# Conformer layer on eight cores: FFN1's block weight sums moved from VectorE into accumulating DMAs, with low weight parts on VectorE and products chained in PSUM

**Trace summary.** The page is one execution under the profiler, slowest core; times in us unless marked ns, Lnnn a source line. Parts: engine busy times, 40 slices in busy tenths (PEclk is TensorE's granted clock), DMA queues, the critical chain, the costliest instruction groups (busy, mean ns, idle before and its releaser), DMA issues.

```text
span 757.4 us, 11868 instructions; the slowest of 8 cores (755.8 to 757.4 us)
## 1 busy us (share of the span) xinstructions
PE 747.6 (99%) x4414; PEld 680.4 (90%) x4414; DVE 639.3 (84%) x885; ACT 403.5 (53%) x639; POOL 304.8 (40%) x212
## 2 busy tenths in 40 slices
PE   8999999999999999999999999999999999999996
PEld 6789999999999999999999998989887777678885
DVE  4999899988989898989897688799578779799996
ACT  4544464444444434343435354552367787688885
POOL 0167987777786868686858600000000000000000
PEclk9999999999999999999999999999999999999999
DMA  8448150505040404041313286794219989999992
GB/s 243 125 148 221 48 168 1 167 1 167 1 154 14 141 29 139 29 130 40 115 53 103 93 234 226 211 298 141 72 60 298 340 296 293 293 324 319 313 330 83
DMA packets 41841, 122.29 MB, mean 161 GB/s; under 512 B 3896, under 2 KB 4024, under 8 KB 41528
## 3 DMA queue, kind: packets, MB, share of 16 engines
q1 hardware_dynamic: 38448, 111.95, 46.5%
q10 hardware_dynamic: 3336, 9.59, 4.6%
HBM read 121.00 MB, written 3.15 MB: 164 GB/s over the span
## 4 chain that ended last, share of the span: by engine, by line
PE 90%; DVE 3%; DMA 2%; issue 2%; POOL 1%; ACT 1%; SPq 0%; DVEq 0%; ACTq 0%
PE ps L659 26%; PE ps L660 26%; PE ps L661 26%; PE ps L858 2%; PE ps L715 2%; PE ps L727 2%; PE ps L930 1%; POOL f_lo L560 1%; PE ps L1011 1%; DVE w_lo L504 1%; DMA x<-x_in 1%; PE ps L1096 1%; DMA w_raw<-weights 1%; ACT w_hi L1166 1%; PE ps L988 1%
## 5 line engine op out<-in xcount | busy, mean ns | idle before, releaser
L659 PE MATMUL ps<-s_hi,f_hi 128*128 128x320 f32 x560 | 173.2, 309 | 0.0
L661 PE MATMUL ps<-s_hi,f_lo 128*128 128x320 f32 x560 | 172.8, 309 | 0.0
L660 PE MATMUL ps<-s_lo,f_hi 128*128 128x320 f32 x560 | 172.8, 309 | 0.0
L560 POOL TENSOR_TENSOR f_lo<-w_raw,f_hi 128x512 fp32r<-128x512 f32 x84 | 122.9, 1476 | 18.8 <-ACT f_hi L1175 18.7
L659 PE MATMUL ps<-hid_hi,f_hi 128*128 128x320 f32 x352 | 109.5, 311 | 0.6 <-DVE x L1766 0.3
L660 PE MATMUL ps<-hid_lo,f_hi 128*128 128x320 f32 x352 | 108.7, 309 | 0.0
L661 PE MATMUL ps<-hid_hi,f_lo 128*128 128x320 f32 x352 | 108.7, 309 | 0.0
L659 PEld LDWEIGHTS ps<-s_hi,f_hi 128*128 128x128 f32 x560 | 105.1, 188 | 0.2
L660 PEld LDWEIGHTS ps<-s_lo,f_hi 128*128 128x128 f32 x560 | 105.1, 188 | 0.1
L661 PEld LDWEIGHTS ps<-s_hi,f_lo 128*128 128x128 f32 x560 | 105.1, 188 | 0.0
L1175 ACT ACTIVATE f_hi<-w_raw 128x512 fp32r<-128x512 f32 x84 | 52.7, 630 | 84.2 <-PE ps L661 84.2
(11 more groups left out here) (232 smaller groups left out, 1476.6 us busy)
## 6 DMA issues: line engine op xcount, KB each, us to landing
w_raw<-weights SPq DMA_DIRECT2D x152, 512.0 KB, 7.0
w_wide<-weights SPq DMA_DIRECT2D x54, 512.0 KB, 10.6
x<-x_in SPq DMA_DIRECT2D x8, 320.0 KB, 8.9
bias_rows<-rel_ext ACTq DMA_DIRECT2D x1, 2560.0 KB
bias<-bias_rows ACTq DMA_DIRECT2D x8, 320.0 KB, 7.5
gates<-b_gate ACTq DMA_DIRECT2D x1, 1536.0 KB, 12.4
w_raw<-weights SPq DMA_DIRECT2D x4, 256.0 KB, 8.5
mem_tok<-mem_in ACTq DMA_DIRECT2D x1, 1024.0 KB, 8.5
```

What stands on the lines that cost most here:

```text
L560: nc.gpsimd.tensor_tensor(f_lo[:, f_slot(p), :], whole_piece(p)[0], f_hi[:, f_slot(p), :].bitcast(F32), ALU.subtract).then_inc(f_lo_done, 1)
L659: nc.tensor.matmul(dst, sh, mh, start=start, stop=False)
L660: nc.tensor.matmul(dst, sh, ml, start=False, stop=False)
L661: return nc.tensor.matmul(dst, sl, mh, start=False, stop=stop)
```

**Old kernel.**

| | before |
|---|---|
| device time, median of 3 | 759.28 us (759.05 to 776.11) |
| span of the profiled execution, slowest core | 757.4 us |
| PE busy | 747.6 us, 99% |
| DVE busy | 639.3 us, 84% |
| ACT busy | 403.5 us, 53% |
| POOL busy | 304.8 us, 40% |

**Reference program.**

```python
def rms_norm(x, g):
    xf = x.astype(jnp.float32)
    y = xf * lax.rsqrt(jnp.mean(xf * xf, axis=-1, keepdims=True) + EPS)
    return (y * g.astype(jnp.float32)).astype(x.dtype)

def swiglu_ffn(h, w_up, w_down):
    a, b = jnp.split(h @ w_up, 2, axis=-1)
    return (jax.nn.silu(a) * b) @ w_down

def reference(x, ...):            # x (1, 1024, 1024) f32, D_FF = 2816
        x = x + 0.5 * swiglu_ffn(rms_norm(x, ffn1_norm[l]), ffn1_w_up[l], ffn1_w_down[l])
        ...                       # convolution, chunked attention, memory attention, gates, w_out
        x = x + 0.5 * swiglu_ffn(rms_norm(x, ffn2_norm[l]), ffn2_w_up[l], ffn2_w_down[l])
    return rms_norm(x, final_norm)
```

**Change tried.** The 7 block products of a group take another form. Three use a plain weight block (products 0, 2 and 6). The weights of the four others are plain sums (no subtraction), made in place in `w_raw`: POOL issues DMAs that read the block to be added from HBM once more and add it (`accum_op`) to a block that has been loaded already. Block (1, 0) is summed up three times in turn, for products 1, 3 and 5; block (0, 0) once, for product 4. Each of the three accumulations onto a block already cut waits for the low part taken from its value before. Gate and value part now lie side by side in one 512 KB unit, so 7 cuts of 1,024 columns stand in for 14 pieces of 512, in four slots instead of six. All low weight parts of FFN1 are taken by VectorE; POOL keeps the hidden low parts, issued between the sums. Products 3 to 6 go on in the PSUM banks of earlier ones (`start=False`): 0, 3, 4 and 6 share one pair of banks, 1 and 5 another; ScalarE or VectorE takes the partial result out between two of a chain. The number of matmuls stays. The rows' sums on VectorE change form likewise, and the banks of the down products and of the memory transposes change.

```diff
-WEIGHT_SUMS = (((1, 0), "add", (1, 1)), ((1, 1),), ((0, 0), "add", (0, 1)), ((0, 0),),
-               ((0, 0), "add", (1, 1)), ((1, 0), "subtract", (0, 0)), ((0, 1), "subtract", (1, 1)))
-ROW_SUMS = (((0, 0),), ((1, 0), "subtract", (0, 0)), ((1, 1),), ((0, 1), "subtract", (1, 1)),
-            ((0, 0), "add", (1, 1)), ((0, 1), "add", (0, 0)), ((1, 0), "add", (1, 1)))
-FIRST = (((1, 0, 1.0), (1, 1, -1.0)), ((0, 0, 1.0),), ((0, 1, 1.0),))
-ADDED = {1: ((1, 0),), 2: ((0, 0),), 3: ((0, 1), (1, 1)), 4: ((0, 0), (1, 1)), 5: ((1, 1),), 6: ((0, 0),)}
-SUBTRACTED = (2,)
-STRASSEN = len(WEIGHT_SUMS)
-UPS = 2 * STRASSEN
-FIRSTS = 2 * len(FIRST)
-ADDS = 2 * sum(len(c) for c in ADDED.values())
-GROUP_SUMS = 2 * sum(len(w) > 1 for w in WEIGHT_SUMS)
-GROUP_PIECES = UPS + 4
+BLOCKS = ((0, 0), (1, 0), (0, 1), (1, 1))
+UPS = 7
+PLAIN_UP = {0: (0, 0), 2: (0, 1), 6: (1, 1)}
+SUMMED = {1: ((1, 0), (1, 1)), 3: ((1, 0), (0, 0)), 4: ((0, 0), (1, 0)), 5: ((1, 0), (0, 1))}
+SUM_ORDER = (1, 4, 3, 5)
+PART_BANK = (4, 6, 0, 4, 4, 6, 4)
+CHAIN_START = (0, 1, 2)
+COPIED = {0: (0, 0, 1.0), 1: (1, 1, -1.0), 3: (0, 1, 1.0), 6: (1, 0, -1.0)}
+COPIES = 2 * len(COPIED)
+ADDED = {2: (0, 0, ALU.add), 4: (1, 1, ALU.subtract), 5: (0, 1, ALU.add)}
+ADDS = 2 * len(ADDED)
+GROUP_CUTS = UPS + 2
+ROWS = 7
+ROW_PLAIN = {0: (0, 0), 2: (1, 0), 5: (1, 1)}
+ROW_SUMS = (1, 3, 4, 6)
+PAIR_OF = (0, 1, 2, 3, 0, 2, 3, 1)
...
+        f_hi_done, f_lo_done, f_used = sem("f_hi_done"), sem("f_lo_done"), sem("f_used")
+        sum_landed = {j: sem(f"sum_landed{j}") for j in SUM_ORDER}
...
+        def cut_used(p):
+            return 2 * (p + 1)
+        def part_used(g, j, part):
...
+        def block_unit(g, block):
+            return up_unit(0, g, BLOCKS.index(block))
+        def whole_cut(p):
+            kind, g, i = CUTS[p]
+            if kind == "down":
+                f = down_unit(0, g, i)
+            else:
+                f = block_unit(g, PLAIN_UP[i] if i in PLAIN_UP else SUMMED[i][0])
+            return w_raw[:, f % F_RAW, :]
+        def whole_wait(engine, p):
+            kind, g, i = CUTS[p]
+            if kind == "down":
+                f_raw_wait(engine, down_unit(0, g, i))
+            elif i in PLAIN_UP:
+                f_raw_wait(engine, block_unit(g, PLAIN_UP[i]))
+            else:
+                engine.wait_ge(sum_landed[i], 16 * g)
...
-        def cut_piece(pool, p):
-            pool.wait_ge(f_hi_done, p + 1)
-            nc.gpsimd.tensor_tensor(f_lo[:, f_slot(p), :], whole_piece(p)[0], f_hi[:, f_slot(p), :].bitcast(F32),
-                                    ALU.subtract).then_inc(f_lo_done, 1)
...
+                    last = max(j for j in range(UPS) if (PLAIN_UP[j] if j in PLAIN_UP else SUMMED[j][0]) == BLOCKS[i])
+                    sp.wait_ge(f_lo_done, cut_up(g, last) + 1)
...
-            hidden_at = {piece_up(g + 1, 1): g for g in range(1, GROUPS - 1)}
-            hidden_at[piece_down(GROUPS - 1, 0, 1)] = GROUPS - 1
-            for p in range(len(ALL_PIECES)):
-                cut_piece(pool, p)
-                if p in hidden_at:
-                    for t in (1, 0):
-                        hidden_lo(nc.gpsimd, pool, hidden_at[p], t, hid_lo_done)
+            def add_block(g, j):
+                to, block = SUMMED[j]
+                f = block_unit(g, to)
+                if j == SUM_ORDER[0]:
+                    f_raw_wait(pool, f)
+                else:
+                    before = max(i for i in range(j) if (PLAIN_UP[i] if i in PLAIN_UP else SUMMED[i][0]) == to)
+                    pool.wait_ge(f_lo_done, cut_up(g, before) + 1)
+                nc.gpsimd.dma_start(w_raw[:, f % F_RAW, :], a["weights"][block_unit(g, block)],
+                                    accum_op=ALU.add).then_inc(sum_landed[j], 16)
+            for g in range(1, GROUPS):
+                for j in SUM_ORDER:
+                    add_block(g, j)
+                    if j == SUM_ORDER[0] and g > 1:
+                        for t in range(2):
+                            hidden_lo(nc.gpsimd, pool, g - 1, t, hid_lo_done)
+            for t in range(2):
+                hidden_lo(nc.gpsimd, pool, GROUPS - 1, t, hid_lo_done)
...
             def up(g, j):
-                m, p = j // 2, piece_up(g, j)
-                if j < 4 and g >= 2:
-                    pe.wait_ge(acc_done, KT * (g - 2) + 6 + j // 2 + 1)
-                elif j < 4 and g == 1:
-                    pe.wait_ge(direct_out, j + 1)
-                elif 4 <= j < 6:
-                    pe.wait_ge(first_done, FIRSTS * (g - 1) + j - 4 + 1)
-                elif j >= 6:
-                    pe.wait_ge(add_done, add_index(g, j - 4 + 1, 0))
+                p = cut_up(g, j)
                 pe.wait_ge(f_lo_done, p + 1)
-                for k in range(KT // 2):
-                    if g == 1 and k % 2 == 0:
-                        row_lo_wait(pe, m, k // 2)
-                    mm = step(bank(j % 4)[:, 0:HN], both(f_hi, f_lo, ALL, f_slot(p), slice(k * P, (k + 1) * P)),
-                              both(s_hi, s_lo, ALL, m, k), k == 0, k == KT // 2 - 1)
-                mm.then_inc(f_used, 1)
+                for part in range(2):
+                    if j in CHAIN_START:
+                        if part == 0 and g == 1:
+                            pe.wait_ge(direct_out, (6, 8, 2)[j])
+                        elif part == 0:
+                            pe.wait_ge(acc_done, KT * (g - 2) + (5, 6, 4)[j] + 1)
+                    elif j == 6:
+                        pe.wait_ge(add_done, add_index(g, 4, part) + 1)
+                    else:
+                        pe.wait_ge(copied_done, copy_index(g, {3: 0, 4: 3, 5: 1}[j], part) + 1)
+                    for k in range(KT // 2):
+                        if g == 1 and part == 0 and k % 2 == 0:
+                            row_lo_wait(pe, j, k // 2)
+                        at_col = part * PIECE + k * P
+                        mm = step(bank(PART_BANK[j] + part)[:, 0:HN],
+                                  both(f_hi, f_lo, ALL, f_slot(p), slice(at_col, at_col + P)),
+                                  both(s_hi, s_lo, ALL, j, k), j in CHAIN_START and k == 0,
+                                  k == KT // 2 - 1, j not in CHAIN_START)
+                    mm.then_inc(f_used, 1)
...
-            def round_pieces(n):
-                for p in range(pieces_cut[0], min(n, len(ALL_PIECES))):
-                    src, q, f = whole_piece(p)
-                    if q is not None:
-                        act.wait_ge(f_sum_done, q + 1)
-                    else:
-                        f_raw_wait(act, f)
-                    if p >= F_CUT:
-                        act.wait_ge(f_used, p - F_CUT + 1)
-                    copy(f_hi[:, f_slot(p), :], src, f_hi_done)
-                pieces_cut[0] = max(pieces_cut[0], min(n, len(ALL_PIECES)))
-            def begin_results(g, j):
-                act.wait_ge(f_used, piece_up(g, j) + 1)
-                if j == 0:
-                    act.wait_ge(prod_done, 2 * g)
-                for tile, half, sign in FIRST[j // 2]:
-                    e = nc.scalar.activation(result(j % 2, tile, half), bank(j % 4)[:, 0:HN], ACT.Copy,
-                                             scale=sign)
-                e.then_inc(first_done, 1)
+            cuts_made = [0]
+            def round_cuts(n):
+                for p in range(cuts_made[0], min(n, len(CUTS))):
+                    whole_wait(act, p)
+                    if p >= CUT:
+                        act.wait_ge(f_used, cut_used(p - CUT))
+                    copy(f_hi[:, f_slot(p), :], whole_cut(p), f_hi_done)
+                cuts_made[0] = max(cuts_made[0], min(n, len(CUTS)))
+            def copy_results(g, j):
+                tile, half, sign = COPIED[j]
+                for part in range(2):
+                    act.wait_ge(f_used, part_used(g, j, part))
+                    if j < 2:
+                        act.wait_ge(prod_done, 2 * (g - 1) + tile + 1)
+                    copy(result(part, tile, half), bank(PART_BANK[j] + part)[:, 0:HN], copied_done, scale=sign)
...
             for kind, g, i in STEPS:
-                if kind == "up" and g == 1 and i >= UPS - 2:
-                    gate_silu(g, UPS - 1 - i)
-                round_pieces(step_piece(kind, g, i) + F_CUT)
+                round_cuts(step_cut(kind, g, i) + CUT)
                 if kind == "up":
-                    if i < FIRSTS:
-                        begin_results(g, i)
-                    if (g, i) == (1, 6):
-                        for t in (1, 0):
+                    if i in COPIED:
+                        copy_results(g, i)
...
-            sums_made = [0]
-            def make_sums(n):
-                for p in range(sums_made[0], min(n, len(ALL_PIECES))):
-                    kind, g, j = ALL_PIECES[p]
-                    if kind == "down" or len(WEIGHT_SUMS[j // 2]) == 1:
-                        continue
-                    first, op, second = WEIGHT_SUMS[j // 2]
```

(168 more changed lines are left out.)

127 lines of the change are left out of this document (53 added, 74 removed).

**Forecast.** The prediction took TensorE to bound FFN1, with relief of other engines off the path and new waits before product 4 adding some 22 us: 759 + 22 = 781 us. It predicted 780 us, range 757 to 830.

**Effect.** Change in run time: +3.8%.

| | before | after |
|---|---|---|
| device time, median of 4 | 759.2 us | 786.7 us (785.4 to 792.5) |
| span of the profiled execution, slowest core | 757.4 us | 783.6 us |
| PE busy | 747.6 us, 99% | 752.9 us, 96% |
| DVE busy | 639.3 us | 552.1 us |
| POOL busy | 304.8 us | 71.7 us |

The kernel became slower: the ratio is 1.038, with a 95% interval of 1.034 to 1.042.

A forecast was written before the change was run, and what follows sets the result against it.

The forecast's parts named there:

- Relief of POOL and VectorE is off the path: In FFN1, work leaving POOL and VectorE was claimed to give back at most a microsecond or two.
- An accumulation lands in 6 to 9 us, 7.5 in the likeliest case: Estimated landing of an accumulating DMA in FFN1, against 5.4 us for a plain load; 7.5 us was used for the forecast.
- ScalarE waits in order for sum 5, so product 4 starts late for the copy of product 3: In FFN1's ups, ScalarE does two high cuts and the 0.44 us copy after sum 5; product 4 starts near 17.5 instead of 14.
- 2 to 2.5 us in each of 10 groups, some 22 us: TensorE's added waits before product 4 in FFN1, after part of the delay relaxes the next group.
- sum 3 land 5 us into the ups and sum 5 at 15: Chain through block (1, 0) with 7.5 us landings; sum 3's cut ends at 7.3 and product 4 starts near 17.5 us.
- the forecast pattern: In FFN1, late sums 3 and 5 make TensorE wait before product 4, 2 to 2.5 us in each of 10 groups.
- 781 us: Forecast sum for the whole kernel: 759 us before plus 22 us of waits in FFN1; stated as 780 us.
- Waits of the forecast kind: TensorE's waits before product 4 in FFN1 for the late sum 5 and the copy behind it, some 22 us in all.

**Why the prediction was right, and which of its steps missed.**

The words used here: a group's seven up products ("ups") are followed by the eight down products ("downs") of the group before. Sum n is the accumulating DMA that makes the weights of product n, and cut n the rounding of these weights on ScalarE and their low part on VectorE. A DMA lands when its completion is signalled.

The main cause of the 27 us: TensorE, which was busy in 99% of the span before, now waits for weight sums that accumulating DMAs make one behind the other on the same block, and ScalarE and VectorE wait for them in order with other work behind. With each sum cut down to 16 columns and every wait kept, the landings fell from a median of about 7 us to 2.5 and the kernel took 762.6 us instead of 786.7. With whole sums and only the next group's cut 1 put behind the first hidden parts and down results, it took 771.7 us in its fastest execution: about 15 of the 27 us hang on the place of that one cut in the queues of ScalarE and VectorE.

1. "Relief of POOL and VectorE is off the path": right. VectorE's busy time fell from 639 to 552 us and POOL's from 305 to 72, and nothing came back, since PE had been busy in 76.00 of 76.00 us of FFN1 at full clock. Even with sums of 16 columns the kernel took 4.0 us more than before.

2. "An accumulation lands in 6 to 9 us, 7.5 in the likeliest case": right as a median, 6.7 to 7.4 us on the eight cores, with single ones from 5.0 to 11.5. The same transfer without adding landed in 4.4 to 5.5. The two landings that the sum rests on, of sums 3 and 5, were not alike, and together were shorter than forecast (step 4).

3. "ScalarE waits in order for sum 5, so product 4 starts late for the copy of product 3": the mechanism is there. One turn of the chain in group 3 to 4, core 4 (start us, us, what), reads:

```profile
159.00 5.62 DMA w_raw<-weights
...
164.90 8.69 DMA w_raw<-weights
...
175.84 0.83 DVE hid_whole L1704
...
177.52 3.59 POOL hid_lo L575 x2
...
181.62 8.75 DMA w_raw<-weights
...
191.49 1.24 DVE f_lo L1646
...
193.01 5.15 DMA w_raw<-weights
```

Reload of block (1, 0), sum 1, behind its cut (not shown) the hidden product, hidden low parts, sum 3, its cut, sum 5. VectorE ends the low part of the next cut 5 at 200.5 us, 41.5 us after the reload began, where TensorE needs 38.5 for a group.

4. "2 to 2.5 us in each of 10 groups, some 22 us": this term was mis-sized. The waits before product 4 came to about 9 us in all on core 4: 2.2 in group 1, 3.9 in group 2, 1.5 and 1.1 in groups 3 and 4, and none after. The forecast had sum 3 land 5 us into the ups and sum 5 at 15, with 7.5 us for each landing. In groups 3 and 4 sum 3 did land at 5.0 and 5.1 us, but sum 5 took only 5.2 to 5.5 us and landed at 12.9 to 13.2. From group 5 on sum 3 took 7.0 to 7.3 us and sum 5 5.1 to 5.4, so that sum 5 landed 11.0 to 11.6 us into the ups, early enough for product 4 at 14. The two landings together came to some 12.4 us instead of 15, which hides the wait. Of the 3.9 us in group 2 some 3.6 are ScalarE's squares of the memory tokens and a table load, which stand between sum 5's cut and the copy. Something near the forecast pattern appeared on one core when the 2560 KB copy of the bias rows was taken out of the early groups: it waited 15.9 us in 9 such places, with 5.3 to 6.6 us for sum 5, and the kernel took 784.8 us.

5. Missed altogether: the longest wait, 8.3 us in group 0's downs (6.1 to 8.5 on the eight cores). The prediction followed sums 3 and 5 and did not ask when sum 1 lands, nor what stands behind cut 1 on VectorE if it is late. Sum 5, the reload and sum 1 took 9.9 + 14.0 + 9.3 = 33 us there while the 2560 KB copy was under way, issued at 48 us and with its last packet at 89; without that copy the gap was gone on every core. The 2.2 us before product 1 of group 1 are of the same kind: group 0's last up results stood behind cut 3 on VectorE.

6. Missed too: the clock. The same 4414 matmuls kept PE busy 5.3 us longer. Behind the rest of 8.3 us the granted clock stood at 0.5 until 94 us, and behind the wait of 3.9 us from 118 to 121. These two stretches make some 3.5 of the 5.3 us; where the rest lies was not located.

So 781 us was near 786.7 by luck in the sum, with terms that made up for each other: about 9 us at product 4 instead of 22, and 8.3 us in the downs, about 2 at product 1 and 5.3 of busier PE that were not in the sum. Waits of the forecast kind come to some 5 us by an estimate from the waits above (2.2 + 1.5 + 1.1, and a little of group 2), not 22. Not settled: why the cores differ in the later groups once the copy is moved, from 5.4 to 15.9 us before product 4. POOL's order, with the hidden low parts ahead of sums 4 and 3, was not tried apart.

**What to carry to other kernels.**

Where one engine is busy all the time at full clock, freeing the others brings nothing, and each result that now comes through a DMA must be held against the time of one turn of the loop: add up every landing, cut and queue that follow one another on the same buffer, each transfer with its own landing; here sum 3, issued right behind sum 4, took 7 to 9 us, and sum 5 little over 5. Then look at what stands behind each wait in the in-order queues: a look-ahead cut that waits for a transfer belongs behind the results that the busy engine needs emptied. Moving a background copy out of the way can leave the slowest core where it was: here it brought 4 us with the held cut and none that shows without it, though the median core gained 5.

**What the runs showed of the hardware.**

An accumulating DMA of 512 KB issued by POOL held POOL for 0.87 us and landed in a median of 6.7 to 7.4 us by core (5.0 to 11.5); the same without adding took 0.53 us and 4.4 to 5.5, and one of 8 KB landed in 2.5 us, so over a third of a landing was there with a sixty-fourth of the bytes. A copy of 640 KB with an outermost dimension of 2 was under way for 20 us, and one of 2560 KB with an outermost dimension of 8 for 36 us; beside the smaller one an accumulating DMA took up to 12.3 us. After a rest of 8.3 us PE did 55 matmuls in 10 us instead of 70 or 71: the granted clock was 0.5 for the first 4 us and 1.00 for the rest.
